# Head norms of a linear-recurrence mixer: the sums of squares as two 512-wide fp32r products with ones, on a high and a low part, in place of four plain fp32 products

## The edit

For norms 0 to 7 (all tiles but the last) the squares are split. ScalarE, after the square, waits for its own result and copies it, rounded to fp32r, into `square_place(i)`, the columns of that tile in `oh`. VectorE then subtracts this high part from the square and leaves the rest, in fp32r, in the square's own place (`sq_low`). TensorE multiplies both with fp32r ones, 512 columns each, adding in the same bank. Norm 8 keeps its four fp32 products. The matrix of ones is declared fp32r and read as fp32 elsewhere. `osq_ready` counts two steps a norm, `osq_low` is a new semaphore, and two older semaphores (`first_inv`, `fin_inv`) are merged into `inv_taken`, with the count of the second offset by the three steps of the first.

```diff
+        sq_low = at("sq_low", [P, NT, HEADS, P], F32R, slot(4))
...
+        def square_place(i):
+
+            return oh[:, :, cols(2 if NORMS[i] == 0 else NORMS[i])]
...
             def head_sums(i, bank):
-                pe.wait_ge(osq_ready, i + 1)
+                if i < NT - 1:
+                    pe.wait_ge(osq_ready, 2 * i + 2)
+                    pe.wait_ge(osq_low, i + 1)
+                    pe.matmul(ps[bank][:, :], ones_r, square_place(i), start=True, stop=False)
+                    pe.matmul(ps[bank][:, :], ones_r, sq_low[:, TILES[NORMS[i]]], start=False, stop=True)\
+                        .then_inc(onorm_mm, 1)
+                    return
+                pe.wait_ge(osq_ready, 2 * i + 1)
                 for h in range(HEADS):
                     mm = pe.matmul(ps[bank][:, h * P:(h + 1) * P], ones[:, :], kt[:, TILES[NORMS[i]], h, :],
                                    start=True, stop=True)
...
+            def square_low(i):
+
+                s = TILES[NORMS[i]]
+                dve.wait_ge(osq_ready, 2 * i + 2)
+                dve.tensor_tensor(sq_low[:, s], kt[:, s], square_place(i).bitcast(F32), ALU.subtract)\
+                    .then_inc(osq_low, 1)
...
                     if q >= 2:
                         take(m - 1)
+                    if p >= 2 and q == 2:
+                        square_low(p - 2 if p < 7 else p - 1)
+                        if p == 6:
+                            square_low(5)
...
                 act.activation(kt[:, TILES[p]], work[:, 0:4, cols(p)], ACT.Square).then_inc(osq_ready, 1)
+                if i < NT - 1:
+                    act.wait_ge(osq_ready, 2 * i + 1)
+                    act.activation(square_place(i), kt[:, TILES[p]], ACT.Copy).then_inc(osq_ready, 1)
```

More of the change, by code:

```diff
@@ L99, in build @@
         first_rms = sem("first_rms")
-        first_inv = sem("first_inv")
+        inv_taken = sem("inv_taken")
         rows_loaded = sem("rows_loaded")
@@ L133, in build @@
         fin_squared = sem("fin_squared")
-        fin_inv = sem("fin_inv")
         x_moved = sem("x_moved")
@@ L193, in build @@
         osq_ready = sem("osq_ready")
+        osq_low = sem("osq_low")
         onorm_mm = sem("onorm_mm")
@@ L281, in build @@
         ident = at("ident", [P, P], F32, ID0)
-        ones = at("ones", [P, P], F32, ON0)
+        ones_r = at("ones_r", [P, P], F32R, ON0)[:, :]
+        ones = ones_r.bitcast(F32)
         vec = at("vec", [P, NVEC + 3], F32, CV0)
@@ L2034, in place_rstd @@
                 dve.wait_ge(first_rms, tb + 1)
-                dve.reciprocal(sst[:, own], sst[:, own]).then_inc(first_inv, 1)
-                dve.wait_ge(first_inv, tb + 1)
+                dve.reciprocal(sst[:, own], sst[:, own]).then_inc(inv_taken, 1)
+                dve.wait_ge(inv_taken, tb + 1)
                 for t in range(3 * tb, 3 * tb + 3):
@@ L2974, in final @@
                     dve.wait_ge(fin_squared, 2 * i + 2)
-                    dve.reciprocal(fin_sums[:, i, 2:3], fin_sums[:, i, 1:2]).then_inc(fin_inv, 1)
+                    dve.reciprocal(fin_sums[:, i, 2:3], fin_sums[:, i, 1:2]).then_inc(inv_taken, 1)
                     if i == 0:
@@ L2979, in final @@
                         dve.wait_ge(y_stored[i % 4], y_loads(CDN - 4 + i % 4) + 16 * (i // 4))
-                    dve.wait_ge(fin_inv, i + 1)
+                    dve.wait_ge(inv_taken, NTB + i + 1)
                     dve.scalar_tensor_tensor(otok[:, i % 4, :], psp[i % 4], fin_sums[:, i, 2:3], fin_gain[:, :],
@@ L4163, in _ @@
                                pattern=[[-1, P]], channel_multiplier=1).then_inc(setup_done, 1)
-            pool.memset(ones[:, :], 1.0)
+            pool.memset(ones, 1.0)
             pool.memset(eps_c, EPS).then_inc(setup_done, 1)
```

## The computation

```python
def rms_norm(x, gain):
    xf = x.astype(jnp.float32)
    y = xf * lax.rsqrt(jnp.mean(xf * xf, axis=-1, keepdims=True) + EPS)
    return (y * gain.astype(jnp.float32)).astype(x.dtype)
...
o, s_new = hgrn2_recurrence(heads(q, A_EXPAND), heads(k, A_EXPAND), heads(log_f, A_EXPAND),
                            heads(i_in, A_HEAD_DIM), s_hgrn)
o = rms_norm(o, out_gain) * jax.nn.silu(heads(g, A_HEAD_DIM).astype(jnp.float32))
```

## Where the time went without the edit

| what | value |
|---|---|
| median of three runs | 2623.04 us (2621.09 to 2626.08) |
| span of the profiled execution | 2621.8 us |
| TensorE busy in the span | 2596.0 us, 99% |
| VectorE busy | 1858.9 us, 71% |
| ScalarE busy | 965.4 us, 37% |
| mean granted TensorE clock | 0.999 of 2.4 GHz |

### Its profile

How to read it: one execution, slowest core, us unless ns; L and a number is a source line. 1 busy time by engine, 2 the same in 40 slices (tenths; PEclk the granted TensorE clock), 3 DMA queues, 4 the chain that set the end, 5 groups by cost and what they waited for, 6 DMA issues and landing times.

```text
span 2621.8 us, 45078 instructions
## 1 busy us (share of the span) xinstructions
PE 2596.0 (99%) x17978; PEld 2530.4 (97%) x17978; DVE 1858.9 (71%) x3132; ACT 965.4 (37%) x1612; POOL 188.8 (7%) x170
## 2 busy tenths in 40 slices
PE   9999999999999999999999999999999999999998
PEld 8989999999999999999888999999999999999998
DVE  3457775697777779888422767688987777778787
ACT  4325563433232324345322312333532323234344
POOL 3111105100000000000000325000000000000000
PEclk9999999999999999999999999999999999999999
DMA  5112002222222248733211213455422222348543
GB/s 154 44 29 61 25 22 71 90 66 73 76 76 76 76 128 295 248 128 114 61 49 33 73 51 116 155 175 201 144 71 85 67 85 67 112 137 305 201 132 138
DMA packets 243105, 282.52 MB, mean 108 GB/s; under 512 B 14555, under 2 KB 164324, under 8 KB 242644
## 3 DMA queue, kind: packets, MB, share of 16 engines
q1 hardware_dynamic: 242868, 279.66, 32.8%
q10 hardware_dynamic: 32, 0.01, 0.0%
HBM read 227.16 MB, written 52.46 MB: 107 GB/s over the span
## 4 chain that ended last, share of the span: by engine, by line
PE 87%; DVE 3%; DMA 2%; ACT 1%; issue 1%; SPq 0%; DVEq 0%; ACTq 0%
PE banks L1690 36%; PE banks L1861 16%; PE banks L1200 8%; PE banks L1907 7%; PE banks L1809 7%; PE banks L1331 4%; PE banks L1368 2%; PE banks L1618 1%; DMA fraw<-in_w_out_ffn 1%; PE banks L1965 1%; PE banks L1639 1%; PE banks L1704 1%; PE banks L1586 0%; DVE fl L2666 0%; DVE flf L2657 0%
## 5 line engine op out<-in xcount | busy, mean ns | idle before, releaser
L1690 PE MATMUL banks<-cx,fh 128*128 128x288 f32 x2720 | 471.9, 295 | 0.0
L1690 PEld LDWEIGHTS banks<-cx,fh 128*128 128x128 f32 x2720 | 398.1, 188 | 1.1 <-issue 0.4
L1690 PE MATMUL banks<-cw,fh 128*128 128x288 f32 x2112 | 366.0, 295 | 3.4 <-issue 2.3
L1690 PEld LDWEIGHTS banks<-cw,fh 128*128 128x128 f32 x2112 | 309.1, 188 | 4.5 <-issue 4.3
L1690 PE MATMUL banks<-cx,fl 128*128 128x288 f32 x1360 | 287.8, 293 | 0.0
L1861 PE MATMUL banks<-ysh,fh 128*128 128x288 f32 x1232 | 264.6, 296 | 1.4 <-DVE ysl L2674 0.9
L3687 ACT ACTIVATE fh<-fraw 128x512 fp32r<-128x512 f32 x220 | 138.5, 630 | 340.7 <-PE banks L1690 285.5
L1861 PE MATMUL banks<-ysl,fh 128*128 128x288 f32 x1232 | 262.0, 293 | 0.0
L1861 PE MATMUL banks<-ysh,fl 128*128 128x288 f32 x1232 | 261.3, 293 | 0.0
L1690 PE MATMUL banks<-cw,fl 128*128 128x288 f32 x1056 | 223.6, 293 | 0.0
L1690 PEld LDWEIGHTS banks<-cx,fl 128*128 128x128 f32 x1360 | 217.2, 187 | 0.0
(11 more groups left out here) (448 smaller groups left out, 5139.2 us busy)
## 6 DMA issues: line engine op xcount, KB each, us to landing
fraw<-in_w_out_ffn SPq DMA_DIRECT2D x264, 256.0 KB, 3.3
fraw<-in_w_in_ffn SPq DMA_DIRECT2D x176, 256.0 KB, 4.2
y_scratch<-gate SPq DMA_DIRECT2D x44, 576.0 KB, 3.3
fraw<-in_w_out_c SPq DMA_DIRECT2D x94, 256.0 KB, 4.1
raw<-in_w_uv_c SPq DMA_DIRECT2D x64, 256.0 KB, 2.8
yb<-y_scratch SPq DMA_DIRECT2D x10, 1440.0 KB, 8.6
raw<-in_w_in_ab SPq DMA_DIRECT2D x40, 256.0 KB, 2.9
y_splits<-stage SPq DMA_DIRECT2D x14, 576.0 KB, 3.2
```

The source lines that it names most:

```text
L1690: mm = pe.matmul(bank[:, M0 + c * CH:M0 + (c + 1) * CH], w[:, pos % RING, k * P:(k + 1) * P], x[:, m, part, c * CH:(c + 1) * CH], start=fi ...
```

## On the chip

The kernel needs nearly the same time, 0.26% more.

The changed kernel takes 2630.97 us (median of 11 runs, 2629.19 to 2633.02), the kernel before 2623.55 in the same session (11 runs, 2621.09 to 2626.08). The ratio is 1.0026 with a 95% interval of 1.0018 to 1.0034, which is 4.7 to 8.9 us longer. The forecast was 2628.8 in a range of 2624.5 to 2633.5, slower likeliest. The whole interval lies above no change; its lower end, 4.7, is a little under the 5.2 us from which the forecast counted a change as slower. The profiled execution has a span of 2630.5 us, 8.7 more than that of before.

A forecast was written before the change was run, and what follows sets the result against it. TensorE, busy 2596.0 of 2621.8 us, was taken to bound the kernel. Seven norms at 0.90 us longer (6.3) less norm 5's 0.46 gave 5.8, added to the 2623.04 median: 2628.8 us, range 2624.5 to 2633.5.

The forecast's parts named there:

- No slack ahead of the sums: At seven tiles TensorE starts the sums 0.18 us after the square, a bare hand-over, so later operands cost in full.
- The operands: Square to sums becomes copy, subtraction and hand-overs: 1.54 us where it was 0.18, so TensorE stands 1.36 us longer.
- The products: On TensorE two fp32r products replace four plain ones per norm, saving 0.46 us (0.39 to 0.54).
- a start behind a wait: Term of the products on TensorE: 0.08 us more for two fp32r products that start behind a wait.
- Norm 5: At p=6 the sums start 2.41 us after the square; the 2.21 us chain fits, saving 0.46 without a wait.
- The net: Seven norms each lose 1.36 - 0.46 = 0.90 us, norm 5 saves 0.46: 5.8 us longer.
- What queues behind: VectorE and ScalarE run about 1.3 us late, covered by their waits of 1.69 and 4.76 us: no cost.
- The narrowest place: p=6: second subtraction holds VectorE until 327.0, level of kk=2 comes at 327.6; up to 0.3 us a tile allowed.
- Cover: Rival: TensorE does other work while the parts form, leaving only the saving, 3.7 us faster, 2619.3 us; 5 in 100.
- given back later: Rival: later TensorE waits shrink or hand-overs prove shorter; only 1 to 4 us longer, 2624 to 2627; 10 in 100.
- Knock-on: Rival: level products of kk=2 or kk=3 wait for late scaled queries; 4.8 us more, 2633.6; 10 in 100.
- The clock: Rival: each 1.36 us wait drops TensorE's clock, doubling the nine products after the sums; 11.7 us more, 2640.5; 2 in 100.

The follow-up runs named there:

- the run of the products alone: Changed kernel without copy, subtraction and their wait; both fp32r products take the rounded square: 2621.32 us, ratio 0.9986 to the kernel before.
- the second profile: Profile of the changed kernel run again with no edit: 2631.12 us, ratio 1.0024 to the kernel before.
- the last experiment: Against the changed kernel with sums moved to kk=2: norm 5's subtraction put ahead of tile 6's window sums; 2622.46 us, ratio 0.9998 to the kernel before.

## Review

### Why the prediction was right

**The path.** No slack ahead of the sums was the reading on which all hung, and the seven waits of 1.3 us, at the seven tiles named, show it. Their sum was put at some 9 us and is 9.0.

**The operands.** Forecast 0.03 + 0.64 + 0.03 + 0.69 + 0.15 = 1.54 us; measured at p=2: 0.03, 0.63, 0.04, 0.69 and 0.14, together 1.53. All five terms came from other places of the same trace, where the same engines did like work on tiles of the same size.

**The products.** Forecast: 0.46 saved per norm. Measured: 0.92 to 0.54, and the three products behind from 0.60 to 0.52 (229.09 to 229.61), so 0.46. The size was right and the reason of one term was not: I put 0.08 for a start behind a wait and gained 0.07 at the products behind. Norm 5 pays the same without a wait, and the run of the products alone without a listed one: it is one cost, of the first fp32r products behind plain ones, that moves from the nine products to the two. A wait in front adds nothing to it (0.31 and 0.32), though between two fp32r products a wait came with as much (0.33 where 0.23 was the rule). The Trainium skill (TensorE: Matmul & The Clock Gate, Back-to-back issue gap) gives about 131 ns for a 512-column product in a sustained stream. The second product here takes 0.23 us, so the trace's rate of 0.227 was the one to use.

**The net.** Forecast 7 x 0.90 - 0.46 = 5.8; measured 7 x 0.885 - 0.44 = 5.75 in the stage, 5.76 in the second profile, and 6.0 between runs of like clock.

**Norm 5.** It waits for nothing, as forecast, but by another way. I had two copies in its chain, 2.21 us; its square stands on ScalarE behind the first copy and the values, and begins only when they are through, so its subtraction ends at 333.55, 1.39 after its square, and the products come at 334.77.

**What queues behind.** VectorE's wait for the level of kk=2 was to shrink from 1.69 to about 1.2 and is 1.24; ScalarE's stays at 4.75. The narrowest place was named rightly: at p=6 the scaled queries end at 333.89 and their level starts at 334.15, unhindered. With 0.15 for the hand-over, 0.1 us was left there.

**The rivals.** Cover was excluded by the same reading; the two runs with the sums a round later show that with cover the split does gain. Nothing was given back later that these profiles show to be of the change: the differences behind the stage, up to 1 us either way, move between executions of one kernel too. Knock-on did not occur, though the last experiment shows its kind: VectorE late, then ScalarE, then TensorE. The clock stayed at 1.00 through seven waits of 1.3 us, so the rule of the Trainium skill that puts an idle TensorE at half its clock (TensorE: Matmul & The Clock Gate, Part 1: The HAM clock gate) did not come into play at waits of this length.

**What the forecast lacked.** It added the 5.8 us to a median and left 2 us to either side for the runs, without knowing what these consist of. Part of them is the clock's fall at 160 us, ahead of the stage: six of the ten profiles have it, at a cost of 0.9 or 2.5 us, and between 20 us and the last 10 none has another; that the runs without a profile are longer by the same fall is inferred from their mean clock. Whoever subtracts the two first profiles finds 8.7 us and would think the terms short by a third; 2.5 of it is that fall, and 0.5 was there before it. The ratio of the runs, 6.8 us (4.7 to 8.9; the medians differ by 7.4), is 1 us above the stage's own sum; its interval holds that sum, and nothing here shows the one microsecond to belong to the change.

### What to carry to other kernels

A faster product on a bounding engine gains only if its operands are as early as before: count from the end of the last producer to the product's start, and where that is a bare hand-over, every step added to the operand is paid in full. Such a split belongs where a round of other work stands between the producer and the consumer; with one round more the same edit changed from +0.88 to -0.40 us a tile, in one profile and at the tiles where no new wait came, and the whole program's time did not show it. And subtract two profiles product by product, along the whole program, before you believe the difference of their spans.

### What the runs showed of the hardware that was not expected

The granted clock of TensorE fell to 0.50 (1.2 GHz) for about 3 to 7 us near 160 us, in or behind a group of 32 recorded products of 16 columns each and with no wait of TensorE, in three of the four profiles of the two kernels (not in the first one of before) and in three of the six of the variants. Runs with a mean clock below 0.999 are about half of all, 40 of 79 of before and 10 of 21 of after, and are 2 us longer. Over the seven waits of 1.3 us between dense stretches the clock stayed at 1.00. What decides in which runs it falls stays open.

The first fp32r product of 512 columns behind plain fp32 products took 0.31 to 0.34 us to the next start, the second 0.23, with and without a wait ahead of the first. Where a wait of 0.16 us stood between the two, the second took 0.33.
